# Eight chunk matrices prepared ahead of the last three token tiles of the latent attention, in a one-core encoder block

## The chip, the cores and the metric

One core of a Trainium2 chip runs the whole program. Its engines work side by side and meet at semaphores: TensorE (PE in the rows; PEld is its weight load), VectorE (DVE), ScalarE (ACT), GpSimd (POOL), and SyncE (SP), which here only issues DMAs. The metric is the device time of one execution in microseconds.

## The reference, cut to what matters

One layer over 1024 tokens of width 1024. A single projection `h @ w_in` feeds three head groups; a SwiGLU follows.

```python
hn = rms_norm(x);  proj = hn @ w_in
qkv = silu(causal_depthwise_conv(proj[..., OFF_QKV:OFF_GATE], conv_w))    # 12 tiles of 128 features
gate = proj[..., OFF_GATE:OFF_A]                                          # 4 tiles, silu
# gated delta rule, chunked:
a_low = where(strict, einsum(k_beta, k) * decay, 0)
w, u = triangular_solve(a_low + eye, ...)
# latent attention (MLA):
q_c = rms_norm(c_q @ w_uq);  k_c, v_c = from (c_kv @ w_ukv), k_rope       # rms_norm, then rotary
o_c = chunk_causal_attention(q_c, k_c, v_c)
o_b = multiscale_pool(...)
x = x + concat([o_a, o_b, o_c]) @ w_out
x = x + (silu(gate_f) * up) @ w_down
```

## The kernel before, in words

Each engine has one program, written out by hand in the order in which it runs; engines wait for each other on counters. There is no scheduler: an instruction that waits holds up everything behind it on its engine.

The stage that the diff touches is the projection. It runs over feature tiles `m` = 0 to 21 (128 features by 1024 tokens each). Tiles 6 to 17 (`M_QKV` = 6 on) are the convolved query, key and value tiles, tiles 18 to 21 (`M_GATE` = 18 on) the gates. For each tile PE runs `gemm` (line 2002): 48 matmuls of 128x512, each fp32 operand being split in a high and a low part. Around one tile:

- ACT makes the high part of the weights of tile m+2 (L1163), DVE the low part (`split_lo`, L1471). PE may start tile m when the low part m is there (`raw_used`) and when tile m-2 has been read out of PSUM (`bank_pair_free`, by DVE's convolution `conv`, four operations at L1587 and L1593; for gates by ACT's silu).
- ACT then applies silu to what `conv` left (L1236), and SP stores it.

Two further jobs are threaded through these tiles.

**Token tiles of the latent attention** (t = 0 to 7, 128 tokens each). At the end of tile m in `FRONT_AT`, PE runs `mla_front_of(t)` (L2056, L2058: three matmuls); ACT squares (L1197 to L1200); inside `conv(m)` DVE runs `mla_means(t)` (L1602 to L1607), POOL a power (L963), and DVE `mla_rotate(t)` (L1615 to L1642). One tile later (`BACK_AT`) PE runs `mla_back_of(t)`: eight transposes (L2065, L2066), after waiting for `mla_qk`, which the last operation of `mla_rotate` raises. ACT moves them (`mla_turn`), SP stores them. Before, FRONT is at tiles 6 to 13 and BACK at 7 to 14.

**Chunk matrices of the delta rule** (c = 0 to 7). In the middle of four tiles (`PREP_AT`, two chunks each) PE runs `key_pairs` (L2078, L2087: 32 matmuls); DVE `key_means` and `key_products` (L1649 to L1663) behind that tile's neighbour's `conv`; ACT `prep_exp`; POOL L972 to L978; SP stores them (`keep_prep`). Before, these are tiles 15 to 18. When all are stored, SP loads their diagonal 32x32 blocks into `u_base`, and DVE inverts them in place of rows and columns: `base_inverses`, 62 dependent operations (L1681, L1684), k = 31 down to 1, with the low part of tile 21's weights put in behind k = 24 (`last_split`).

After tile 21 the rounds of the delta rule and the attention begin. SP first loads the second chunk (`qkvf[1]`, L686), decays and keys, moves the pool result to `oT`, then stores the inverse blocks (L696) and loads them back as `N_` (L701). The first round's program is `FIRST_ROUND`. PE's first products are the scores of token tile 7 (L2202), then chunk 0 and chunk 1; ACT squares both chunks' queries (L1265) ahead of the first softmax exponential (L1283). The transposes of `N_` on PE are L2131.

Of the kernel before, what the change touches and what calls it, by code (L numbers as in the profile page):

```python
# [56 lines left out]
def hybrid_block(nc, e_d, a_d, diag_d, n_d, qkv_d, qk_d, x2_d, hid_d, hs_d, wt_d, x, positions, attn_norm, w_in, conv_w, a_log, dt_bias, gdn_out_norm, pool_w, pool_scale,  # L57
# [91 lines left out]
    r = Region(R3_REST)  # L149
    kch = [r.take(f"kch{b}", [P, GDN_HEADS, P]) for b in range(4)]  # L150
    kk_diag = [r.take(f"kk_diag{b}", [P, GDN_HEADS, P]) for b in range(2)]
    gtg = [r.take(f"gtg{b}", [P, GDN_HEADS, P]) for b in range(2)]
    assert r.at <= R3_REST + 17 * 1024
# [110 lines left out]
    with ctx:  # L264
# [160 lines left out]
        def heads_of(m):  # L425
            return m[:, :].unsqueeze(1).broadcast_to([P, 4, P])
# [138 lines left out]
        def _(sp):  # L565
# [65 lines left out]
            for m in range(1, IN_ALL + KEEP_LAG):  # L631
# [18 lines left out]
                if done == M_GATE - 2:  # L650
                    for b in range(2):
                        sp.wait_ge(prep_kept[b], PREP_DMAS * 16 * TT // 2)
                    sp.dma_start(u_base[:, :, :], diag_d.rearrange("q c h i j -> (q c h) i j")).then_inc(u_loaded, 16)
                if done == M_GATE - 1:
                    for s in range(2):
                        sp.wait_ge(qk_kept[s], 2 * 16 * TT // 2)
                    for half in range(2):
                        cols_h = slice(half * BANK, (half + 1) * BANK)
                        sp.dma_start(qh[0:QK, cols_h], qk_halves[0, half, :, :]).then_inc(queries_loaded[half], 16)
                    for half in range(2):  # L660
                        cols_h = slice(half * BANK, (half + 1) * BANK)
                        sp.dma_start(kT[0:QK, :, cols_h], qk_halves[:, 2 + half, :, :].rearrange("h p n -> p h n")).then_inc(kT_loaded, 16)
                    for s in range(2):
                        sp.wait_ge(qkv_kept[s], 16 * QKV_TILES // 2)
                    sp.dma_start(qkvf[0][:, :, :], qkv_d[:, :, 0:P].rearrange("f p n -> p f n")).then_inc(chunk_loaded[0], 16)
# [249 lines left out]
        def _(pool):  # L915
# [45 lines left out]
            for t in range(TT):  # L961
# [4 lines left out]
            pool.wait_ge(mla_front, TT)  # L966
            pool.wait_ge(mid_dve.sem, mid_dve.after("g"))
            for pair in PREP_AT.values():
# [7 lines left out]
                for c in pair:  # L976
                    pool.wait_ge(decay_exp, c + 1)
                    pool.tensor_tensor(pE[c % 2][:, :, :], pE[c % 2][:, :, :], heads_of(le), ALU.mult).then_inc(decay_masked, 1)  # L978
            k_halves = kT[QK:QK + 1, :, :].rearrange("p h (t c) -> p (h t) c", c=P)
# [9 lines left out]
            pool.wait_ge(raw_used, M_GATE + 2)  # L989
            link(pool.memset(n_base[:, :, :], 0.0))  # L990
            pool.memset(n_base[:, :, :].rearrange("p i j -> p (i j)")[:, 0:BASE * BASE:BASE + 1], 1.0).then_inc(filled, 1)


# [131 lines left out]
        def _(act):  # L1125
# [94 lines left out]
            for m in range(M_QKV, IN_ALL):  # L1220
# [23 lines left out]
                if m == M_GATE + 1:  # L1244
# [185 lines left out]
        def _(dve):  # L1430
# [213 lines left out]
            def key_means(c):  # L1644
# [4 lines left out]
                link(dve.tensor_tensor(kk_diag[b][:, :, :], heads_view(ps[:, 6 + b, :]), heads_of(ident), ALU.mult))  # L1649
                link(dve.tensor_reduce(k_ss[b][:, 0, :], kk_diag[b][:, :, :], axis=AX.X, op=ALU.add))  # L1650
# [14 lines left out]
            SPLIT_AT = 24  # L1665

            def last_split():
                m = IN_ALL - 1
                dve.wait_ge(gemm_done, m - 1)
                split_lo(m, m % 2, m % RAW)  # L1670

            def base_inverses():
# [3 lines left out]
                for k in range(BASE - 1, 0, -1):  # L1676
# [10 lines left out]
                    if k == SPLIT_AT:  # L1687
                        last_split()

            for m in range(M_QKV, IN_ALL):  # L1690
                if m < M_GATE or m + 3 < IN_ALL:
                    dve.wait_ge(gemm_done, m + 1)
                if m + 3 < IN_ALL:
                    split_lo(m + 2, m % 2, (m + 2) % RAW)
                if m < M_GATE:
                    conv(m)
# [263 lines left out]
        def _(pe):  # L1960
# [86 lines left out]
            def mla_front_of(t):  # L2047
# [21 lines left out]
            def key_pairs(pair):  # L2069
                for c in pair:  # L2070
                    b = c % 2
                    pe.wait_ge(kch_loaded[c % 4], 16 * (c // 4 + 1))
                    if c == 0:
                        pe.wait_ge(mla_turned, TT)
# [15 lines left out]
            for m in range(M_QKV, IN_ALL):  # L2090
# [11 lines left out]
                if m == M_GATE + 1:  # L2102
                    pe.wait_ge(a_ready, TT)
                    pe.wait_ge(decay_exp, TT)
# [296 lines left out]
```

## Time and profile before

| | us |
|---|---|
| median of 3 runs | 1267.94 (1267.55 to 1269.01) |
| the profiled execution | 1267.8, its span 1266.0 |
| PE busy | 1225.5 (97%) |
| DVE busy | 826.8 (65%) |
| ACT busy | 470.7 (37%) |
| POOL busy | 410.7 (32%) |

In the span, tiles 6 to 21 and what is threaded through them run from about 98 to 318 us, the four rounds of delta rule and attention from 318 to about 525 us, the output projection and the SwiGLU after that. All positions below are microseconds from the start of the span.

A row of the timeline reads: start, duration, engine, line, operation, out<-in with shapes, count, and in brackets how long the engine had been idle and what released it. Rows that are merged span several instructions.

### The profile page before, as it was taken

To read this page: it belongs to the slowest core of one execution; us is meant where nothing else is said; L and a number is where in the kernel's file an instruction comes from. 1 tells how busy PE (TensorE), PEld (TensorE's weight loads), DVE (VectorE), ACT (ScalarE), POOL (GpSimd) and SP (SyncE) were. 2 spreads that over 40 slices of the span, in tenths; PEclk is the share of its full clock that TensorE was granted. 3 is DMA by queue.
4 is the path that set the end of the run, shared out by engine and by line. 5 is a ranking of instruction groups with operands and counts; after the bars stand their busy time and mean duration, and the time that the engine had idled before them with its cause. 6 is when DMAs were issued, how large, how long until landed. Compare 5 with 4: busy or idle time off the path is not lost.

```text
span 1266.0 us, 17440 instructions
## 1 busy us (share of the span) xinstructions
PE 1225.5 (97%) x6188; PEld 1024.7 (81%) x6188; DVE 826.8 (65%) x1261; ACT 470.7 (37%) x776; POOL 410.7 (32%) x371
## 2 busy tenths in 40 slices
PE   6999999999899999899999999999999999999998
PEld 6888777887788888888778888888888887888887
DVE  5546878786566666634675666565566579677776
ACT  5221322441343343323553333333333344344342
POOL 6001111342112222201664656675575456100000
PEclk9998999999899999999999999999999999999999
DMA  7411343535822221032414665653667349584544
GB/s 232 124 43 34 87 130 108 163 126 158 258 86 69 72 62 50 1 126 91 133 51 150 211 208 170 210 202 118 196 233 265 108 144 311 181 261 144 175 126 174
DMA packets 190886, 183.17 MB, mean 145 GB/s; under 512 B 19598, under 2 KB 146908, under 8 KB 190812
## 3 DMA queue, kind: packets, MB, share of 16 engines
q1 hardware_dynamic: 190688, 182.16, 45.4%
q8 instruction: 44, 0.72, 0.2%
q14 instruction: 30, 0.25, 0.1%
q10 hardware_dynamic: 124, 0.04, 0.0%
HBM read 124.50 MB, written 56.62 MB: 143 GB/s over the span
## 4 chain that ended last, share of the span: by engine, by line
PE 77%; DVE 11%; issue 4%; ACT 3%; POOL 3%; DMA 2%; ACTq 0%; SPq 0%; DVEq 0%; POOLq 0%
PE ps L2355 30%; PE ps L2360 14%; PE ps L2002 11%; PE ps L2126 5%; PE ps L2266 5%; PE ps L2233 2%; PE ps L2202 2%; PE ps L2221 1%; PE ps L1980 1%; DVE stage L1593 1%; DVE wop_lo L1872 1%; POOL mla_sc L963 1%; DVE xop L1856 1%; DVE row_stat L1804 1%; PE ps L2131 1%
## 5 line engine op out<-in xcount | busy, mean ns | idle before, releaser
L2355 PE MATMUL ps<-xop,wop_hi 128*128 128x512 f32 x1232 | 379.8, 390 | 1.7 <-DVE wop_lo L1872 1.0
L2355 PEld LDWEIGHTS ps<-xop,wop_hi 128*128 128x128 f32 x1232 | 230.8, 188 | 51.0 <-issue 2.3
L2355 PE MATMUL ps<-xop,wop_lo 128*128 128x512 f32 x616 | 239.7, 389 | 0.0
L2360 PE MATMUL ps<-dop,wop_hi 128*128 128x512 f32 x440 | 136.1, 390 | 2.3 <-DVE x L1954 2.2
L2355 PEld LDWEIGHTS ps<-xop,wop_lo 128*128 128x128 f32 x616 | 115.6, 188 | 24.2
L1872 DVE TENSOR_TENSOR wop_lo<-w_sumS,wop_hi 128x512 fp32r<-128x512 f32 (+1 forms) x104 | 88.8, 856 | 67.0 <-ACT wop_hi L1351 67.0
L1872 DVE TENSOR_TENSOR wop_lo<-w_pair,wop_hi 128x512 fp32r<-128x512 f32 (+1 forms) x76 | 86.0, 1133 | 36.1 <-ACT wop_hi L1351 36.0
L2002 PE MATMUL ps<-act_hi,w_hi 128*128 128x512 f32 x320 | 104.2, 407 | 0.2 <-DVE stage L1593 0.2
L1954 DVE TENSOR_TENSOR x<-x,ps 128x512 f32<-128x512 f32 x112 | 76.5, 683 | 37.2 <-PE ps L2360 37.2
L2002 PE MATMUL ps<-act_lo,w_hi 128*128 128x512 f32 x320 | 99.6, 393 | 0.0
L2360 PEld LDWEIGHTS ps<-dop,wop_hi 128*128 128x128 f32 x440 | 82.1, 188 | 21.5 <-DVE wop_lo L1872 3.0
L2002 PE MATMUL ps<-act_hi,w_lo 128*128 128x512 f32 x320 | 99.5, 392 | 0.0
L2360 PE MATMUL ps<-dop,wop_lo 128*128 128x512 f32 x220 | 85.7, 389 | 0.0
L1351 ACT ACTIVATE wop_hi<-w_sumS 128x512 fp32r<-128x512 f32 (+1 forms) x104 | 63.2, 610 | 57.6 <-PE ps L2355 42.5
L2002 PEld LDWEIGHTS ps<-act_hi,w_hi 128*128 128x128 f32 x320 | 60.4, 191 | 16.2 <-issue 4.7
L2002 PEld LDWEIGHTS ps<-act_lo,w_hi 128*128 128x128 f32 x320 | 60.7, 190 | 13.0
L2002 PEld LDWEIGHTS ps<-act_hi,w_lo 128*128 128x128 f32 x320 | 60.7, 190 | 12.9
L1351 ACT ACTIVATE wop_hi<-w_pair 128x512 fp32r<-128x512 f32 (+1 forms) x76 | 46.4, 611 | 60.9 <-PE ps L2355 48.2
L1471 DVE TENSOR_TENSOR w_lo<-raw,w_hi 128x1024 fp32r<-128x1024 f32 x20 | 27.0, 1349 | 55.8 <-ACT w_hi L1163 55.8
L1067 POOL TENSOR_TENSOR w_sumS<-w_pair 128x512 f32<-128x512 f32 (+1 forms) x26 | 33.8, 1300 | 65.0 <-DVE wop_lo L1872 50.3
L2360 PEld LDWEIGHTS ps<-dop,wop_lo 128*128 128x128 f32 x220 | 41.3, 188 | 8.6
L1593 DVE SCALAR_TENSOR_TENSOR stage<-ps,cols,stage 128x1023 f32<-128x1023 f32 (+2 forms) x36 | 46.0, 1279 | 0.7
(315 smaller groups left out, 2288.3 us busy)
## 6 DMA issues: line engine op xcount, KB each, us to landing
w_pair<-in_w_gate_up SPq DMA_DIRECT2D x44, 512.0 KB, 5.3
hidden<-up SPq DMA_DIRECT2D x22, 512.0 KB, 3.0
wd_rows<-in_w_down SPq DMA_DIRECT2D x22, 512.0 KB, 5.4
raw<-in_w_in SPq DMA_DIRECT2D x21, 512.0 KB, 4.3
wd_raw<-down_sums SPq DMA_DIRECT2D x12, 768.0 KB, 8.5
down_sums<-wd_rows SPq DMA_DIRECT2D x33, 256.0 KB, 2.6
wd_raw<-in_w_down SPq DMA_DIRECT2D x9, 768.0 KB, 7.4
qkv_kept<-qkv_st SPq DMA_DIRECT2D x12, 512.0 KB, 5.3
```

The lines of the kernel that those rows point to most:

```text
L1067: pool.tensor_tensor(s1, a21, a22, ALU.add).then_inc(sums_ready, 1)
L1351: act.activation(wop_hi[q % RING][:, 0:kh, :], src, ACT.Copy).then_inc(wop_high, 1)
L1471: dve.tensor_tensor(w_lo[slot][:, :, :], raw[rawslot][:, :, :], w_hi[slot][:, :, :].bitcast(f32), ALU.subtract).then_inc(raw_used, 1)
L1593: op = dve.scalar_tensor_tensor(dst[:, d:SEQ], src[:, 0:SEQ - d], tap(3 - d), dst[:, d:SEQ], ALU.mult, ALU.add)
L1872: dve.tensor_tensor(wop_lo[q % RING][:, 0:kh, :], src, wop_hi[q % RING][:, 0:kh, :].bitcast(f32), ALU.subtract).then_inc(wop_ready, 1)
L1954: dve.tensor_tensor(part, part, bank, ALU.add).then_inc(added, 1)
L2002: last = pe.matmul(ps[0:rows, pair + h, :], w[:, k, 0:rows], a[:, k, h * BANK:(h + 1) * BANK], start=(k == 0 and w is whi and a is a_hi), ...
L2126: last = pe.matmul(ps[:, out_bank, h * P:(h + 1) * P], lhs(h), rhs(h), start=True, stop=True)
L2202: pe.matmul(ps[:, 4 + h, 0:n], qh[0:QK, t * P:(t + 1) * P], kT[0:QK, ds(i, 1), h * BANK:h * BANK + n].rearrange("p a n -> p (a n)"), start ...
L2266: last = pe.matmul(ps[:, op_pair[t] + h, :], o, w[:, k, h * BANK:(h + 1) * BANK], start=(k == 0 and len(parts) == 2 and w is w_out_hi), st ...
L2355: last = pe.matmul(ps[:, bank, :].rearrange("p (t n) -> p t n", n=P), w[:, k, :], a[:, k, :, :], start=(p in ("P1", "P2", "P7") and k == 0 ...
L2360: last = pe.matmul(ps[:, bank, :], w[:, k, :], a[:, k, :], start=(p in ("P1", "P2", "P7") and k == 0 and w is wop_hi[s] and a is hi), stop ...
```

## The change

The chunk matrices move three tiles ahead, to tiles 12 to 15. The token tiles 0 to 4 keep their places (FRONT at 6 to 10), and token tiles 5, 6 and 7 come behind the chunk matrices: FRONT at 16, 17 and 18, BACK at 17, 18 and 19. Since tile 18 has no `conv`, the DVE part of token tile 7 is put into `base_inverses`, together with the low part of tile 20's weights, behind k = 20; the low part of tile 21's comes behind k = 8. `base_inverses` follows `conv(17)` directly. The pool's matmuls and moves go from behind tile 19 to behind tile 20, the loads of the attention's queries and keys from the end of the SP program's pass 17 to that of pass 19. Buffers of the chunk matrices move to another region, since `cT` is still read, and `kk_diag` becomes one buffer instead of two.

```diff
-        M_PREP = M_QKV + 9
+        M_PREP = M_QKV + 6
+        BEFORE_PREP = 5
-        FRONT_AT = {M_FRONT + t: t for t in range(TT)}
-        BACK_AT = {M_FRONT + 1 + t: t for t in range(TT)}
+        FRONT_AT = {M_FRONT + t if t < BEFORE_PREP else M_PREP + 4 + t - BEFORE_PREP: t for t in range(TT)}
+        BACK_AT = {m + 1: t for m, t in FRONT_AT.items()}
...
-                        sp.wait_ge(mla_front, TT)
...
                 if done == M_GATE - 2:
                     for b in range(2):
                         sp.wait_ge(prep_kept[b], PREP_DMAS * 16 * TT // 2)
+                    sp.wait_ge(raw_used, M_GATE + 1)
                     sp.dma_start(u_base[:, :, :], ...)
-                if done == M_GATE - 1:
+                if done == M_GATE + 1:
                     # queries and keys of the attention: qh, kT
...
-            SPLIT_AT = 24
-            def last_split():
-                m = IN_ALL - 1
+            SPLITS_AT = {20: IN_ALL - 2, 8: IN_ALL - 1}
+            def split_between(m):
                 dve.wait_ge(gemm_done, m - 1)
                 split_lo(m, m % 2, m % RAW)
+                if m - 2 in FRONT_AT:
+                    mla_means(FRONT_AT[m - 2])
+                    mla_rotate(FRONT_AT[m - 2])
...
-                    if k == SPLIT_AT:
-                        last_split()
-            for m in range(M_QKV, IN_ALL):
+                    if k in SPLITS_AT:
+                        split_between(SPLITS_AT[k])
+            for m in range(M_QKV, M_GATE):
...
                 if t >= 2:
                     pe.wait_ge(mla_turned, t - 1)
+                if t == BEFORE_PREP:
+                    pe.wait_ge(a_ready, TT)
+                    pe.wait_ge(decay_exp, TT)
...
-                if m == M_GATE + 1:
-                    pe.wait_ge(a_ready, TT)
-                    pe.wait_ge(decay_exp, TT)
+                if m == M_GATE + 2:
                     pe.wait_ge(pw_loaded, (POOL_GROUPS + 2) * 16)
                     pe.wait_ge(mla_turned, TT)
```

POOL's powers of token tiles 5 and 6, the fill of `n_base`, and the power of token tile 7 follow its chunk work in that order; ACT moves the pool result in its pass 20 instead of 19.

How DVE's program stands inside `base_inverses`. Before, at the place where the weights' low part is put in (`w_lo_108` is tile 21's; `solve_tmp` and `n_base` are the inversion):

```order
L1681 TENSOR_TENSOR solve_tmp<-u_base,n_base 128x175
L1684 TENSOR_TENSOR n_base<-n_base,solve_tmp 128x25x7
L1681 TENSOR_TENSOR solve_tmp<-u_base,n_base 128x192
L1684 TENSOR_TENSOR n_base<-n_base,solve_tmp 128x24x8
L1471 TENSOR_TENSOR w_lo_108<-raw_110,w_hi_106 128x1024
L1681 TENSOR_TENSOR solve_tmp<-u_base,n_base 128x207
L1684 TENSOR_TENSOR n_base<-n_base,solve_tmp 128x23x9
L1681 TENSOR_TENSOR solve_tmp<-u_base,n_base 128x220
```

In the changed program, where the first of the two low parts is put in (`w_lo_107` is tile 20's, `mla_sc` and `qk_91` belong to token tile 7):

```order
L1688 TENSOR_TENSOR solve_tmp<-u_base,n_base 128x240
L1691 TENSOR_TENSOR n_base<-n_base,solve_tmp 128x20x12
L1476 TENSOR_TENSOR w_lo_107<-raw_109,w_hi_105 128x1024
L1607 TENSOR_REDUCE mla_sc_100<-qk_sq_93 128x4
L1608 TENSOR_REDUCE mla_sc_100<-qk_sq_93 128x4
L1609 TENSOR_SCALAR mla_sc_100<-mla_sc_100,tok_sc_67 128x4
L1610 TENSOR_SCALAR mla_sc_100<-mla_sc_100,tok_sc_67,kr_ss 128x4
L1612 TENSOR_SCALAR mla_sc_100<-mla_sc_100 128x8
L1620 TENSOR_SCALAR mla_sc_100<-mla_sc_100,tok_sc_67 128x4
L1622 TENSOR_SCALAR mla_sc_100<-mla_sc_100,tok_sc_67 128x4
L1626 TENSOR_TENSOR qk_91<-ps,mla_sc_100 128x384
L1628 TENSOR_TENSOR qk_91<-ps,mla_sc_100 128x4x64
```

The inversion now stops behind k = 20 (20x12) for the low part and for the means and the rotation of token tile 7, seventeen operations, of which the first nine stand here; before, it stopped once, for one low part.

How PE's program stands between tiles 19 and 20. Before (L2002 is `gemm`, L2109 the pool's matmuls):

```order
L2002 MATMUL ps<-act_hi,w_hi_106 128x512 x2
L2002 MATMUL ps<-act_lo,w_hi_106 128x512 x2
L2002 MATMUL ps<-act_hi,w_lo_108 128x512 x2
L2109 MATMUL ps<-pz,pw 128x512 x4
L2002 MATMUL ps<-act_hi,w_hi_105 128x512 x2
L2002 MATMUL ps<-act_lo,w_hi_105 128x512 x2
L2002 MATMUL ps<-act_hi,w_lo_107 128x512 x2
```

In the changed program (L2006 is `gemm`, L2072 and L2073 are the transposes of token tile 7):

```order
L2006 MATMUL ps<-act_lo,w_hi_106 128x512 x2
L2006 MATMUL ps<-act_hi,w_lo_108 128x512 x2
L2072 MATMUL ps<-ident,qk_91 96x128
L2073 MATMUL ps<-ident,qk_91 96x128
L2072 MATMUL ps<-ident,qk_91 96x128
L2073 MATMUL ps<-ident,qk_91 96x128
L2072 MATMUL ps<-ident,qk_91 96x128
L2073 MATMUL ps<-ident,qk_91 96x128
L2072 MATMUL ps<-ident,qk_91 96x128
L2073 MATMUL ps<-ident,qk_91 96x128
L2006 MATMUL ps<-act_hi,w_hi_105 128x512 x2
```

Between these two tiles the pool's matmuls have gone, and the eight transposes of token tile 7 have come, which wait for DVE's last rotation operation.

## Rows read from the trace of the kernel before

**Rows 1.** Waits of PE, 90 to 345 us: us in total, times, longest.

```profile
PE ps L2126 <- DMA qkvf<-qkv_kept: 2.5, 1, 2.5
```

**Rows 2.** Timeline of PE at tile 9 and the start of tile 10.

```profile
140.84 1.03 PE L2002 MATMUL ps<-act_hi,w_hi 128*128 128x512 f32 x2
...
152.16 0.27 PE L2065 MATMUL ps<-ident,qk 128*96 128x128 f32 x1
...
153.03 1.46 PE L2056 MATMUL ps<-wuq,cT 128*128 128x384 f32 x4
...
154.78 1.03 PE L2002 MATMUL ps<-act_hi,w_hi 128*128 128x512 f32 x2
```

**Rows 3.** Timeline of DVE beside tile 9, with token tile 3.

```profile
140.38 1.22 DVE L1471 TENSOR_TENSOR w_lo<-raw,w_hi 128x1024 fp32r<-128x1024 f32 x1 [2.14 <-ACT w_hi L1163]
...
144.16 0.55 DVE L1602 TENSOR_REDUCE mla_sc<-qk_sq 128x4 f32<-128x384 f32 x1
...
147.52 0.23 DVE L1615 TENSOR_SCALAR mla_sc<-mla_sc,tok_sc 128x4 f32<-128x4 f32 x1 [0.64 <-POOL mla_sc L963]
...
150.64 0.28 DVE L1642 TENSOR_TENSOR qk<-rot 128x128 f32<-128x128 f32 x1
150.84 1.27 DVE L1593 SCALAR_TENSOR_TENSOR stage<-ps,cols,stage 128x1021 f32<-128x1021 f32 x1
154.26 1.23 DVE L1471 TENSOR_TENSOR w_lo<-raw,w_hi 128x1024 fp32r<-128x1024 f32 x1 [2.14 <-ACT w_hi L1163]
```

**Rows 4.** Timeline of PE: first matmuls of tile 15 and of tile 19.

```profile
223.18 0.70 PE L2002 MATMUL ps<-act_hi,w_hi 128*128 128x512 f32 x2 [0.21 <-DVE stage L1593]
...
281.33 0.61 PE L2002 MATMUL ps<-act_hi,w_hi 128*128 128x512 f32 x2
```

**Rows 5.** Chain of waits, one gemm without interruption: start, us, what.

```profile
232.47 10.89 PE ps L2002 x48
```

**Rows 6.** Timeline of DVE: end of the chunk stretch, then the inversion.

```profile
272.89 2.06 DVE L1471 TENSOR_TENSOR w_lo<-raw,w_hi 128x1024 fp32r<-128x1024 f32 x1
...
288.96 1.22 DVE L1471 TENSOR_TENSOR w_lo<-raw,w_hi 128x1024 fp32r<-128x1024 f32 x1
299.74 0.21 DVE L1681 TENSOR_TENSOR solve_tmp<-u_base,n_base 128x31 f32<-128x31 f32 x1 [9.56 <-DMA u_base<-blocks_kept]
...
304.74 1.22 DVE L1471 TENSOR_TENSOR w_lo<-raw,w_hi 128x1024 fp32r<-128x1024 f32 x1
...
309.28 0.42 DVE L1681 TENSOR_TENSOR solve_tmp<-u_base,n_base 128x247 f32<-128x247 f32 x1
...
324.14 0.48 DVE L1710 MEMSET S<- 128x512 f32 x1
...
324.81 1.22 DVE L1804 TENSOR_REDUCE row_stat<-ps 128x1 f32<-128x1024 f32 x1
```

**Rows 7.** Chain of waits behind tile 21: start, us, what.

```profile
317.61 6.55 DMA qkvf<-qkv_kept
...
324.83 1.28 ACT L1283
...
327.39 1.11 PE ps L2221 x4
...
337.12 0.67 PE ps L2221 x4
```

**Rows 8.** Timeline of PE: first transposes of the inverse blocks.

```profile
336.39 0.66 PE L2131 MATMUL ps<-ident,N 128*128 128x128 f32 x4 [0.75 <-DMA N<-inverse_kept]
```

**Rows 9.** Four stretches: us, busy PE, PEld, DVE, ACT, POOL, PEclk, DMA, GB/s.

```profile
96.40:103.30 6.90, 6.90 (x21) 5.64 (x22) 6.69 (x11) 0.00 (x0) 0.00 (x0) 0.51 0.18 54
317.61:345.20 27.59, 22.68 (x132) 20.17 (x133) 14.82 (x42) 9.68 (x15) 4.49 (x4) 0.81 0.87 272
338.80:342.20 3.40, 3.40 (x18) 3.40 (x18) 0.00 (x0) 0.49 (x1) 0.00 (x0) 0.50 1.01 411
372.00:522.00 150.00, 138.21 (x1101) 125.85 (x1099) 100.43 (x215) 59.23 (x125) 35.86 (x30) 1.00 0.20 59
```

More of the change, by code:

```diff
@@ L148, in hybrid_block @@
     assert r.at <= SBUF_END, r.at - SBUF_END
-    r = Region(R3_REST)
+    r = Region(R2 + 48 * 1024)
     kch = [r.take(f"kch{b}", [P, GDN_HEADS, P]) for b in range(4)]
-    kk_diag = [r.take(f"kk_diag{b}", [P, GDN_HEADS, P]) for b in range(2)]
-    gtg = [r.take(f"gtg{b}", [P, GDN_HEADS, P]) for b in range(2)]
-    assert r.at <= R3_REST + 17 * 1024
+    r = Region(R2 + 60 * 1024)
+    kk_diag = r.take("kk_diag", [P, GDN_HEADS, P])
+    gtg = [r.take("gtg0", [P, GDN_HEADS, P]), Region(R2 + 44 * 1024).take("gtg1", [P, GDN_HEADS, P])]
     r = Region(R3 + 24 * 1024)
@@ L662, in _ @@
                         sp.dma_start(kT[0:QK, :, cols_h], qk_halves[:, 2 + half, :, :].rearrange("h p n -> p h n")).then_inc(kT_loaded, 16)
+                if done == M_GATE - 1:
                     for s in range(2):
@@ L960, in _, with mla_power @@
             pool.tensor_tensor(lat_rstd, lat_ms, half_neg[:, :], ALU.pow).then_inc(lat_ready, 1)
-            for t in range(TT):
+            def mla_power(t):
                 pool.wait_ge(mla_ms, t + 1)
@@ L964, in _ @@
                                    ALU.pow).then_inc(mla_pow, 1)
-            pool.wait_ge(mla_front, TT)
+            for t in range(BEFORE_PREP):
+                mla_power(t)
             pool.wait_ge(mid_dve.sem, mid_dve.after("g"))
@@ L978, in _ @@
                     pool.tensor_tensor(pE[c % 2][:, :, :], pE[c % 2][:, :, :], heads_of(le), ALU.mult).then_inc(decay_masked, 1)
+            mla_power(BEFORE_PREP)
+            mla_power(BEFORE_PREP + 1)
+            pool.wait_ge(raw_used, M_GATE + 2)
+            link(pool.memset(n_base[:, :, :], 0.0))
+            pool.memset(n_base[:, :, :].rearrange("p i j -> p (i j)")[:, 0:BASE * BASE:BASE + 1], 1.0).then_inc(filled, 1)
+            mla_power(TT - 1)
             k_halves = kT[QK:QK + 1, :, :].rearrange("p h (t c) -> p (h t) c", c=P)
@@ L988, in _ @@
             pool.wait_ge(mask_rows, 2)
-            pool.wait_ge(raw_used, M_GATE + 2)
-            link(pool.memset(n_base[:, :, :], 0.0))
-            pool.memset(n_base[:, :, :].rearrange("p i j -> p (i j)")[:, 0:BASE * BASE:BASE + 1], 1.0).then_inc(filled, 1)
             for c_ in gg:
@@ L1648, in key_means @@
                     dve.wait_ge(key_len, c - 1)
-                link(dve.tensor_tensor(kk_diag[b][:, :, :], heads_view(ps[:, 6 + b, :]), heads_of(ident), ALU.mult))
-                link(dve.tensor_reduce(k_ss[b][:, 0, :], kk_diag[b][:, :, :], axis=AX.X, op=ALU.add))
+                link(dve.tensor_tensor(kk_diag[:, :, :], heads_view(ps[:, 6 + b, :]), heads_of(ident), ALU.mult))
+                link(dve.tensor_reduce(k_ss[b][:, 0, :], kk_diag[:, :, :], axis=AX.X, op=ALU.add))
                 dve.tensor_scalar(k_ss[b][:, 0, :], k_ss[b][:, 0, :], EPS, None, ALU.add).then_inc(key_ss, 1)
@@ L1686, in base_inverses @@
                     done += 2
-                    if k == SPLIT_AT:
-                        last_split()
-            for m in range(M_QKV, IN_ALL):
[L1691 to L1696, printed above, removed]
+                    if k in SPLITS_AT:
+                        split_between(SPLITS_AT[k])
+            for m in range(M_QKV, M_GATE):
+                dve.wait_ge(gemm_done, m + 1)
+                split_lo(m + 2, m % 2, (m + 2) % RAW)
+                conv(m)
                 if m + 1 in PREP_AT:
@@ L2073, in key_pairs @@
                     if c == 0:
-                        pe.wait_ge(mla_turned, TT)
+                        pe.wait_ge(mla_turned, BEFORE_PREP)
                     if c >= 2:
@@ L2101, in _ @@
                     mla_front_of(FRONT_AT[m])
-                if m == M_GATE + 1:
-                    pe.wait_ge(a_ready, TT)
-                    pe.wait_ge(decay_exp, TT)
+                if m == M_GATE + 2:
                     pe.wait_ge(pw_loaded, (POOL_GROUPS + 2) * 16)
```

1 line of the change is left out of this document (added).

## The prediction, made before the changed kernel was run

> **What bounds the kernel now.** I read the busy shares first, then PE's waits, then the chain of waits, then the timelines of PE and DVE side by side. PE is busy 1225.5 of 1266.0 us, so I ask where it is not. Through the projection, 98 to 318 us, it is never idle but for 0.21 us ahead of tile 15 [rows 4]. So nothing that is moved within this stretch can be won there; it can only be lost. Its longest single wait behind the projection is 2.5 us for a DMA, the second chunk of the convolved tiles [rows 1], and the 27.6 us of the entry into the rounds hold 22.68 busy us, at a mean granted clock of 0.81 [rows 9]. That is the one place near the change with something to give.
>
> What the reader is to see in the timelines is how near DVE stands behind PE. With a token tile beside it, PE takes 154.78 - 140.84 = 13.94 us for a tile, and DVE 154.26 - 140.38 = 13.88 us [rows 2, 3]. Of the latter, 2.15 us are a loop through ACT: `conv` ends at 152.11, ACT runs its silu and the high part, and only then comes DVE's next low part at 154.26. DVE ends the rotation at 150.92, which is 10.54 us behind its low part, and PE wants it at 152.16 [rows 2, 3]. A lateness of over about 1.2 us on DVE thus reaches PE.
>
> **What the block solve's move can bring.** Before, the inversion runs from 299.74 to 324.14, that is 6.5 us beyond the end of tile 21 at 317.6 [rows 6, 7]. Now it ends ahead of tile 21's end (worked out below). What does this free? The chain behind tile 21 goes through the DMA of the second chunk (6.55 us), ACT's square of it, a table load at 324.83 and the exponential, to PE's transposes at 327.39 [rows 7]. The reduction on DVE that the exponential also needs ran from 324.81 to 326.03 [rows 6], beside the table load, which ended at 326.11. Without DVE's lateness the exponential would start at the same moment: what is late next is ACT, behind the same DMA, whose issue waits for tile 21 now as before. The other thing freed is the store and reload of the inverse blocks. SP can issue the store once the DMAs ahead of it are issued, some 2 us earlier. PE waited 0.75 us for the reload before its transposes at 336.39 [rows 8], but the next transposes, at 337.12, wait for the exponential of token tile 6, on the chain [rows 7]; ACT's move of the former comes behind that exponential too. So it is worth between 0 and 0.75 us; I take 0, since the chain has no step of it.
>
> **What the new order costs on PE.** PE's work is the same, all instructions are there again: only stalls count. I chase PE and DVE with the durations of before.
>
> - *Tile 12.* The chunk stretch begins three tiles earlier, at 223.18 - 3 x 13.94 = 181.36. DVE gains 0.06 us a tile on PE and has had three tiles fewer to do it; PE waited for DVE's convolution there already [rows 4]. So 0.2 us later: 181.56.
> - *The chunk tiles 12 to 15* are tiles 15 to 18 of before, work and waits alike: 281.33 - 223.18 = 58.15 us for PE [rows 4], so tile 16 starts at 239.7. DVE ends its last chunk products 288.96 - 223.18 = 65.78 us behind the start of the stretch [rows 4, 6]: 247.3, or 7.6 us into tile 16. Before, this cost nothing, as no convolution followed. Now three do.
> - *Tile 17.* Tile 16's 48 matmuls take 10.9 us [rows 5], the front of token tile 5 154.78 - 153.03 = 1.75 us [rows 2]: PE could start tile 17 at 252.3. It needs `conv(15)`. DVE does the low part of tile 17 (1.22 us, as the one at 288.96; the 2.06 us of that at 272.89 fell beside POOL's chunk work [rows 6]) and four operations of 1.28 us each [rows 3]: 247.3 + 6.3 = 253.65, and PE starts at 253.8. Stall 1.5 us; with a low part of 2.06 us it would be 2.3.
> - *Back of token tile 5.* DVE's next low part is 2.15 us on, at 255.8, its rotation ends 10.54 us behind that, at 266.35. Tile 17 is through at 253.8 + 11.0 = 264.8. Stall 1.6 us, to 266.4. `conv(16)` ends 11.73 us behind 255.8, at 267.55.
> - *Tile 18* starts 2.62 us on (back and front) at 269.0 and is through at 280.3 (11.32 us [rows 2]). DVE's low part is at 267.55 + 2.15 = 269.7, its rotation ends at 280.2: no stall. `conv(17)` ends at 281.4. Tile 19: from 283.0 to 294.3.
> - *Back of token tile 7.* The inversion starts at 281.4; its blocks are there, since SP loads them behind the store of tile 16's silu (about 269), and POOL's fill follows the low part of tile 19, 270.9, and the power of token tile 6. So it starts beside tile 19, not beside tile 18. Down to k = 20 with one low part took 309.28 - 299.74 = 9.54 us [rows 6]: 290.95. Means, POOL's power and rotation took 150.92 - 144.16 = 6.76 us [rows 3], with a `conv` operation in POOL's shadow that there is none of here; nothing else can move up. So 297.7. PE wants it at 294.3: stall 3.4 us.
>
> The rest hides: k = 19 to 1 take 324.14 - 309.28 = 14.9 us, with the second low part 16.0 us, so DVE is free at 313.7, and tile 21 ends at about 324. The low part of tile 21 is there at about 309.5, beside tile 20. Queries and keys of the attention, issued after the last transposes are moved (about 300) and stored, need until about 315 and have 9 us to spare. The pool's result is moved in tile 21's time. The sum of stalls is 0.2 + 1.5 + 1.6 + 3.4 = 6.7 us, less 0.3, as tile 17 behind a stall runs in 11.0 us and not 11.32: **6.4 us**.
>
> **The clock.** An idle PE has a second price in this trace. The granted clock stood at 0.51 of full speed (about 1.2 of 2.4 GHz) from 96.4 to 103.3, at 0.50 from 338.8 to 342.2, and low for part of the entry, behind the 2.5 us wait [rows 1, 9]. In the rounds proper, 372 to 522, PE is idle 11.8 us in many small gaps and the clock stays at 1.00 [rows 9]. One solid gap of 3.4 us is longer than that of 2.5 us which a fall followed, so I count on one fall there, and on none behind the gaps of 1.5 and 1.6 us. A low stretch of 3.4 us costs 1.7 us of dense work at most, one of 6.9 us 3.4 us, less what of it lies in the gap. I take 2.4 us, between the two, and keep 0 and 3.4 as ends.
>
> The fall at 338.8 came right behind two groups of transposes with short gaps, at 336.39 and 337.12 [rows 7, 8]; both long stalls foreseen here are followed by eight transposes. The Trainium skill, "TensorE: Matmul & The Clock Gate", section "Part 4: PE-mode transpose", says that transposes do not count as a busy PE in the way matmuls do. That rule speaks against this change: by it the quiet behind tile 19 is 3.4 + 0.9 = 4.3 us and the one behind tile 17 2.5 us, and both could bring the clock down; the sum would then be that of the second fall below. By the 372 to 522 stretch, which also holds transposes, it need not.
>
> So: 1267.8 (the profiled execution; 0.14 us under the median) + 6.4 + 2.4 = **1276.6 us**.
>
> **Rivals.**
> - *The stalls come, the clock holds* (20%): 1267.8 + 6.4 = 1274.2. For it: 11.8 us of gaps in the rounds without a fall. Against it: those are many and short.
> - *A second fall*, behind the 1.6 us gap and the transposes that follow it (12%): another 1.7 to 3.4 us, 1279.1. For it: PE was 0.75 us idle shortly ahead of the fall at 338.8 [rows 8], which needs less than this gap.
> - *Faster: the entry was held by DVE after all* (10%). Were DVE's 6.5 us the true hold, the entry could lose its 4.9 idle us and the low clock's share, 0.19 x 27.6 = 5.2 us, 10.1 in all, and 1267.8 + 6.4 - 10.1 = 1264.1. It decides once it is worth more than 6.4 us. Against it: the exponential could not start before 326.11 for ACT's own reasons.
> - *No change*, as DVE catches up through its ACT loop and the inversion is started early enough (5%): 1267.8.
>
> That leaves 53% for the forecast, whose own range is 1275.2 to 1278.2. The range that holds 8 in 10 reaches from the clock that holds, with stalls somewhat smaller, to the second fall: 1272.5 to 1279.5. A measurement of this kernel can tell 0.2%, 2.5 us, from no change. Faster by more: 10%. Within it: 6%. Slower: 84%.
>
> **What would show it.** PE's waits should name DVE's rotation twice (about 1.6 and 3.4 us) and `conv` once (1.5 us) between 250 and 300, and PEclk should drop just behind the last of them. Tile 21 should end near 324 to 327, the wait for the chunk's DMA stand at about 2.5 us as before, and the entry take 27 to 28 us. The prediction is wrong if PE has no wait of over 1 us behind tile 19, or if the entry is shorter by over 2 us.

## The result, and the profile of the changed kernel

The changed kernel takes 1276.88 us (median of 4 executions, 1275.88 to 1277.29), the kernel before beside it 1268.2 us. The ratio is 1.0065, 95% interval 1.0052 to 1.0078: slower by 8.7 us. The profiled execution took 1277.05 us, its span 1275.3, 9.3 us longer than that of before. Timed once more, later, the same kernel had 1277.63 us beside 1268.35, ratio 1.0072 (1.0057 to 1.0086). The ratios here and below are estimated from all executions of both kernels and not from the two medians, and they can differ from the quotient of the medians by up to 0.0008, no more than half the width of their intervals.

PE's waits come first. The columns are us in total, times, longest; the view goes from tile 12 to the rounds.

```profile
PE ps L2072 <- DVE qk L1647: 4.8, 3, 3.2
PE ps L2131 <- DMA qkvf<-qkv_kept: 1.8, 1, 1.8
PE ps L2006 <- DVE stage L1598: 1.1, 2, 0.9
PE ps L2136 <- DMA N<-inverse_kept: 1.1, 1, 1.1
```

The first and third groups had only 0.21 us in the projection before [rows 4]; the second is that of [rows 1]. The wait for the second chunk is 1.8 us instead of 2.5, as the chunk landed 6.02 us behind its issue instead of 6.55. The timeline of PE shows where the others lie: tile 12, tile 17, and the backs of token tiles 5, 6 and 7.

```profile
180.61 0.70 PE L2006 MATMUL ps<-act_hi,w_hi 128*128 128x512 f32 x2 [0.20 <-DVE stage L1598]
...
252.92 0.70 PE L2006 MATMUL ps<-act_hi,w_hi 128*128 128x512 f32 x2 [0.94 <-DVE stage L1598]
...
265.52 0.31 PE L2072 MATMUL ps<-ident,qk 128*96 128x128 f32 x1 [1.44 <-DVE qk L1647]
...
279.85 0.32 PE L2072 MATMUL ps<-ident,qk 128*96 128x128 f32 x1 [0.19 <-DVE qk L1647]
...
297.20 0.31 PE L2072 MATMUL ps<-ident,qk 128*96 128x128 f32 x1 [3.21 <-DVE qk L1647]
```

DVE beside it: the low part of tile 17 behind the last chunk products, that of tile 18, the end of token tile 5's rotation, the first step of the block solve, and then the low part of tile 20 and token tile 7 inside the solve.

```profile
246.41 1.22 DVE L1476 TENSOR_TENSOR w_lo<-raw,w_hi 128x1024 fp32r<-128x1024 f32 x1
...
254.92 1.23 DVE L1476 TENSOR_TENSOR w_lo<-raw,w_hi 128x1024 fp32r<-128x1024 f32 x1 [2.14 <-ACT w_hi L1168]
...
265.18 0.28 DVE L1647 TENSOR_TENSOR qk<-rot 128x128 f32<-128x128 f32 x1
...
280.91 0.20 DVE L1688 TENSOR_TENSOR solve_tmp<-u_base,n_base 128x31 f32<-128x31 f32 x1
...
289.31 1.22 DVE L1476 TENSOR_TENSOR w_lo<-raw,w_hi 128x1024 fp32r<-128x1024 f32 x1
...
293.74 0.23 DVE L1620 TENSOR_SCALAR mla_sc<-mla_sc,tok_sc 128x4 f32<-128x4 f32 x1 [1.75 <-POOL mla_sc L966]
...
296.86 0.28 DVE L1647 TENSOR_TENSOR qk<-rot 128x128 f32<-128x128 f32 x1
...
323.69 0.48 DVE L1714 MEMSET S<- 128x512 f32 x1 [10.80 <-PE ps L2006]
```

Each wait of PE ends where a row of DVE ends: 265.46 and 297.14 are the ends of the two rotations. The last row shows the solve hidden: DVE stood idle for 10.80 us ahead of tile 21's end, where before it came 6.5 us behind it [rows 6]. But nothing came of it, as ACT shows behind tile 21:

```profile
323.55 1.02 ACT L1247 ACTIVATE sgT<-ps 128x1024 f32<-128x1024 f32 x1 [9.77 <-PE ps L2006]
...
329.59 0.63 ACT L1270 ACTIVATE kd<-qkvf 128x512 f32<-128x512 f32 x1 [4.49 <-DMA qkvf<-qkv_kept]
330.24 1.28 ACT L1288 ACT_TABLE_LOAD   x1
331.53 1.11 ACT L1288 ACTIVATE probs<-ps,row_stat 128x1024 f32<-128x1024 f32 x1
```

DMA, square, table load, exponential: these are the steps of [rows 7], in the same order and almost as long. From tile 21's end to the first round's product with the state it took 37.96 us, and 37.17 before. The mean granted clock over this window was 0.82, and 0.86 before. The row of the changed kernel (us, then busy PE, PEld, DVE, ACT, POOL, granted clock, DMA share, GB/s):

```profile
323.55:361.51 37.96, 31.88 (x189) 28.00 (x190) 13.04 (x29) 14.22 (x24) 4.52 (x4) 0.82 0.68 215
```

So of the 9.3 us, 5.9 are there by tile 21's end (323.55 against 317.6). That is 6.9 us of waits, counted from start to start of the tiles, less 1.0 that the early stretch of [rows 9] gave back, since in this execution it was half as long at the low clock: the front of token tile 4 starts at 165.97 here and at 166.97 before. 0.8 come at the entry, 0.6 at one wait of the down projection of the SwiGLU (1.11 against 0.57 us), and 2.0 in the last 30 us, where DVE waited 2.70 us for ACT. The last did not return in the next profile of the same kernel, so I count it to that execution.

### The profile page after: what moved, and what is told of

Same layout as the page of the kernel before. It is cut to its first block, busy times and chain, and to the rows that moved or that the text cites. A ratio compares the mean times of both kernels' runs of the same rounds, so it can differ in the third digit from the quotient of the medians.

```text
span 1275.3 us, 17436 instructions
## 1 busy us (share of the span) xinstructions
PE 1227.7 (96%) x6188; PEld 1024.6 (80%) x6188; DVE 826.4 (65%) x1261; ACT 470.5 (37%) x776; POOL 410.2 (32%) x371
## 4 chain that ended last, share of the span: by engine, by line
PE 69%; DVE 15%; issue 6%; POOL 3%; ACT 3%; DMA 2%; SPq 1%; ACTq 0%; DVEq 0%; POOLq 0%
PE ps L2360 30%; PE ps L2365 12%; PE ps L2006 6%; PE ps L2131 5%; PE ps L2271 5%; DVE stage L1598 3%; PE ps L2238 2%; PE ps L2207 2%; PE ps L1984 1%; DVE wop_lo L1876 1%; DVE w_lo L1476 1%; PE ps L2226 1%; DVE stage L1592 1%; POOL mla_sc L966 1%; DVE xop L1860 1%
## 5 line engine op out<-in xcount | busy, mean ns | idle before, releaser
L2006 PE MATMUL ps<-act_hi,w_hi 128*128 128x512 f32 x320 | 103.6, 405 | 1.1 <-DVE stage L1598 1.1
L2006 PE MATMUL ps<-act_lo,w_hi 128*128 128x512 f32 x320 | 99.1, 391 | 0.0
L2006 PE MATMUL ps<-act_hi,w_lo 128*128 128x512 f32 x320 | 99.1, 391 | 0.0
L2006 PEld LDWEIGHTS ps<-act_hi,w_hi 128*128 128x128 f32 x320 | 59.8, 189 | 17.3 <-issue 6.0
L2006 PEld LDWEIGHTS ps<-act_lo,w_hi 128*128 128x128 f32 x320 | 60.5, 189 | 12.9
L2006 PEld LDWEIGHTS ps<-act_hi,w_lo 128*128 128x128 f32 x320 | 60.4, 189 | 12.7
L1808 DVE TENSOR_REDUCE row_stat<-ps 128x1 f32<-128x1024 f32 (+7 forms) x32 | 24.2, 757 | 34.8 <-PE ps L2211 34.6
```

The source lines that it names most:

```text
L2006: last = pe.matmul(ps[0:rows, pair + h, :], w[:, k, 0:rows], a[:, k, h * BANK:(h + 1) * BANK], start=(k == 0 and w is whi and a is a_hi), ...
```

## The experiments

**The changed kernel again** (twice, once with a profile alone, once timed).

> The changed kernel as it is, profiled a second time, to see which parts of its trace belong to the program and which to one execution. If everything that I read is the program's: the waits in front of token tile 5's and 7's second half are again 1.44 and 3.2 us, tile 21's product ends at 323.5 us from the start, the stretch behind tile 21 runs 27.6 us to the first gemm, the clock there falls for about 7 us, and a wait of 1.4 us on VectorE stands 18 us before the end. If the clock's stretches (3.4 or 6.8 us) and the wait near the end are one execution's: the stalls return to 0.1 us, but the low stretches behind the one-column products and behind tile 21 come out at another length, or the wait at the end is gone, and the profiled execution's time differs from 1277.05 us by 1 to 3 us.

> The changed kernel once more, timed beside the kernel before: how often TensorE's clock falls behind the gap of 3.2 us. In the first profile of it the clock stayed at full speed there, in the second it fell for one stretch of 3.4 us. If the fall is a matter of where the gap lies against the clock's own windows, this profile shows either, the waits themselves are again 0.94, 1.44 and 3.2 us, and single times spread by some 2 us about 1277. If the fall were the rule in the first place, this profile shows it too, and if the second profile was an exception, it is absent here.

The waits are the program's: all three profiles have 0.91 to 0.94, 1.43 to 1.44 and 3.16 to 3.21 us at the three places. The clock is not. The same stretch, 294 to 310, in the first, second and third profile (us, then busy PE, PEld, DVE, ACT, POOL, granted clock, DMA share, GB/s):

```profile
294.00:310.00 16.00, 12.80 (x59) 10.42 (x60) 14.97 (x40) 4.00 (x5) 4.66 (x4) 1.00 0.46 121
```

```profile
294.00:310.00 16.00, 12.81 (x55) 10.46 (x54) 14.37 (x39) 3.23 (x4) 5.29 (x5) 0.89 0.34 93
```

```profile
294.00:310.00 16.00, 12.84 (x49) 10.54 (x49) 14.97 (x41) 3.23 (x4) 4.64 (x4) 0.79 0.42 108
```

The same gap brought the clock down to 1.2 GHz for none, about 3.4 and about 6.8 us. From the end of the gap (297.20, 298.13, 297.29) to tile 21's end (323.55, 326.00, 326.48) it took 26.35, 27.87 and 29.19 us: the fall costs 0, 1.5 and 2.8 us, 1.4 in the mean. The low stretches behind tile 21 moved about in the same way: the first profile had its second one from 343.5 to 350.3, the second profile from 359.4 to 362.8. The clocks of the other executions fit this mean. The nine executions of the changed kernel had a mean granted clock of 0.9917, the 90 of the kernel before that ran beside the kernels of this section 0.9928. By my estimate that is 0.0011 x 2 x 1277 = 2.8 us more at half clock, worth at most 1.4 us of dense work.

**VectorE's part of token tile 7 four steps earlier.**

```diff
-            SPLITS_AT = {20: IN_ALL - 2, 8: IN_ALL - 1}
+            SPLITS_AT = {24: IN_ALL - 2, 8: IN_ALL - 1}
```

> The changed kernel with VectorE's part of token tile 7 put four steps of the block solve earlier (behind step 24 instead of step 20). My theory (TensorE waits in front of token tile 7's second half for VectorE, which is in the solve, and what is lost there reaches the end one for one): VectorE's rotation ends at 293.6 us instead of 297.1, TensorE wants it at 293.9, so the wait of 3.2 us falls to 0 to 0.3 us, tile 21 ends at 320.1 us, and the time is 3.2 to 3.5 us less than the changed kernel's, about 1273.5 us. Rival (the gap costs nothing of itself because the DMAs at the entry, or the second chunk, are what the end waits for): less than 1 us gained, 1276 to 1277. Rival (the clock falls behind a gap only where it is longer than 3 us, and one of the low stretches at the entry came from it): 5.9 us gained, 1271.

Measured: 1271.54 us (12 executions), ratio to before 1.0029 (1.0020 to 1.0038). The wait of 3.2 us is gone and tile 21 ends at 320.90. The clock in the same stretch:

```profile
294.00:310.00 16.00, 16.00 (x69) 11.95 (x68) 14.90 (x37) 5.26 (x6) 4.65 (x4) 1.00 0.56 142
```

The gain is 5.3 to 6.1 us against the two medians of the changed kernel, and 4.6 to 5.5 us by the ratios, which take out what the kernel before did at the same time. My theory put it at the length of the gap, 3.2 to 3.5 us; with the 1.4 us of clock above it is 4.9. The excess is 1 to 2.6 us, and the intervals of the two ratios together are about 2 us wide to each side, so these times alone do not prove a second price. The three profiles show it directly: the gap costs its own length and, in two of three, a low clock on top. The time is close to the 1271 of my second rival, which put a low stretch at the entry down to the gap. I can't show that: behind tile 21 the low stretches add up to 10.2 us in this profile and to 13.7, 10.2 and 10.2 us in the three of the changed kernel.

**The same part six steps later.**

```diff
-            SPLITS_AT = {20: IN_ALL - 2, 8: IN_ALL - 1}
+            SPLITS_AT = {14: IN_ALL - 2, 8: IN_ALL - 1}
```

> The changed kernel with VectorE's part of token tile 7 put six steps of the block solve later (behind step 14 instead of step 20). Theory: VectorE's rotation ends 5.3 us later, at 302.4 us, the gap on TensorE grows from 3.5 to 8.8 us, tile 21 ends at 328.9 us, and the time is 1276.9 + 5.3 = 1282.2 us if the gap costs its own length alone. If TensorE's clock falls behind a gap of that length, as it did not behind the one of 3.5 us, the windows behind it show a granted clock of 0.50 over some 3.4 us or more of busy time, at the price of about 2.4 us on top: 1284.6 us. Rival (the end of the stretch is set by transfers or by VectorE's end of the solve, which do not move): 1277 to 1279 us.

Measured: 1282.57 us (4 executions), 1.0111 (1.0096 to 1.0125) of before. PE:

```profile
303.93 0.45 PE L2072 MATMUL ps<-ident,qk 128*96 128x128 f32 x1 [8.67 <-DVE qk L1647]
```

The wait grew by 5.46 us. The granted clock was low from 298.3 to 308.5, so that it was low as PE came back: it took 28.53 us from there to tile 21's end, 2.2 more than the shortest of the three above. The time rose by 4.9 to 5.7 us. The number is thus the one that I expected if the clock held, while the clock did fall: the price of the gap of 3.2 us already holds a fall in two of three profiles, and no more than the added length can be told in the difference.

**Most of the block solve left out of the kernel before** (steps 23 to 2; its inverses are wrong by them).

```diff
-                for k in range(BASE - 1, 0, -1):
+                for k in [*range(BASE - 1, SPLIT_AT - 1, -1), 1]:
```

> The kernel before with 22 of the block solve's 31 steps (k = 23 to 2, all of those that stand behind the last tile's split) left out, so that its inverses are wrong by those steps. It prices what the change was meant to hide. Theory (the stretch behind tile 21 is held by the second chunk's load, the square on ScalarE and the exponential behind it, not by VectorE's solve): the time stays within 0.8 us of the kernel before, 1267.4 to 1268.2 us; the most that can go is the 0.75 us wait for the reload of the inverses. Rival (VectorE's solve up to 324.8 us, or the store and reload of the inverses behind it, holds the stretch): 3 to 7 us less, 1261 to 1265 us.

Measured: 1268.56 us (11 executions) beside 1267.96, ratio 0.9997 (0.9987 to 1.0007). DVE was idle 11.57 us before tile 21's end, and the entry went as before:

```profile
317.38 0.48 DVE L1710 MEMSET S<- 128x512 f32 x1 [11.57 <-PE ps L2002]
...
324.89 0.69 DVE L1737 TENSOR_TENSOR attn<-ps,E 128x512 f32<-128x512 f32 x1 [4.01 <-DMA E<-decay_kept]
```

So the thing that the change hides was worth nothing, and this is shown, not argued: a kernel without most of it is no faster.

**GpSimd's masks ahead of the key lengths** (with the four steps earlier kept).

```diff
                 for c in pair:
+                    pool.wait_ge(decay_exp, c + 1)
+                    pool.tensor_tensor(pE[...], pE[...], heads_of(le), ALU.mult).then_inc(decay_masked, 1)
+                for c in pair:
                     pool.wait_ge(key_ss, c + 1)
                     pool.tensor_tensor(k_len[:, c, :], k_ss[...], half_pos, ALU.pow).then_inc(key_len, 1)
-                for c in pair:
-                    # the two masks
```

> k24, and in GpSimd's program the two decay masks of a pair put ahead of the two key lengths. In k24 VectorE waits 1.96 to 1.98 us for the second thing GpSimd does (the mask), four times, once in each pair of chunks; the exponentials that the mask needs are done before the key sums that the lengths need. Theory (VectorE's lateness behind the last pair is what TensorE waits for in front of tile 17 and in front of token tile 5's second half, 1.5 and 1.6 us from start to start): VectorE's products of the last pair end 2.0 us earlier, the wait in front of tile 17 is gone, 1.1 us is left in front of token tile 5's second half, and the time is 2.0 us under k24: 1269.5 us. Rival (what TensorE waits for there is the split and the tile itself, not the lateness): 1271 to 1272 us, and the same two waits of 0.94 and 1.44 us.

Measured: 1268.65 us (11 executions), 2.9 under the kernel with the four steps earlier alone (3.7 by the ratios), 8.2 to 9.0 under the changed one; ratio to before 1.0 (0.9991 to 1.0009). So with its waits mended the changed order takes what the kernel before takes, which says a second time that the hidden solve brings nothing. Both waits are gone, not one and a half. DVE shows what I had missed; first the kernel it starts from, the first product of each pair, then this one:

```profile
195.56 0.69 DVE L1667 TENSOR_TENSOR pA<-ps,pE 128x512 f32<-128x512 f32 x1 [1.97 <-POOL pE L982]
...
211.76 0.69 DVE L1667 TENSOR_TENSOR pA<-ps,pE 128x512 f32<-128x512 f32 x1 [1.98 <-POOL pE L982]
...
244.13 0.69 DVE L1667 TENSOR_TENSOR pA<-ps,pE 128x512 f32<-128x512 f32 x1 [1.96 <-POOL pE L982]
```

```profile
193.90 0.69 DVE L1667 TENSOR_TENSOR pA<-ps,pE 128x512 f32<-128x512 f32 x1
...
208.57 0.69 DVE L1667 TENSOR_TENSOR pA<-ps,pE 128x512 f32<-128x512 f32 x1
...
238.15 0.69 DVE L1667 TENSOR_TENSOR pA<-ps,pE 128x512 f32<-128x512 f32 x1
```

PE's key products, the start of each pair, lie 14.47 us apart in both (186.91 and 201.38 in the first). DVE's pairs lay 16.19 us apart and now 14.7 to 14.9. It fell back 1.7 us in each pair, three times over. The 2 us wait for the mask was thus not paid once, at the end, as I had taken it, but in each pair, and the lateness that reached tile 17 was its sum: against PE's key products of the same pair, DVE's last pair came 5.0 us sooner than in the kernel of the first fence, where I had expected 2.0.

**The entry in another order, on the kernel before.**

```diff
+        AT_ENTRY = [AT_ENTRY[i] for i in (0, 2, 3, 6, 1, 5, 4, 7, 8)]
```

> The kernel before with the first round's entry in another order on all engines (chunk 0's start, last scores, chunk 0's products and transposes, and only then chunk 1's start), so that the first exponential on ScalarE stands ahead of the square that waits for the second chunk's load. Theory: in the kernel before VectorE is in the block solve until 324.1 us and its row statistics end at 326.0 us, so the first exponential, at 326.1 us, can't start earlier; only TensorE's wait for the load is filled with transposes, and the reload of the inverses, which stands behind the solve, comes to be waited for: 1266.5 to 1268.2 us, within 0.12% of the kernel before. Rival (the load alone holds the entry, and the solve doesn't even with the load out of the way): 2 us or more less, 1266 us or under.

Measured: 1268.11 us (11 executions, 1266.14 to 1273.01), ratio 1.0003 (0.9993 to 1.0013). As the theory had it, ACT's table load came at once and the exponential waited for DVE, which was in the solve:

```profile
318.08 1.28 ACT L1285 ACT_TABLE_LOAD   x1
324.72 1.11 ACT L1285 ACTIVATE probs<-ps,row_stat 128x1024 f32<-128x1024 f32 x1 [5.36 <-DVE row_stat L1806]
```

But PE's wait was not filled with transposes: it waited 4.76 us for DVE's product with the decay matrix, which stands behind the solve and the row statistics on DVE, instead of 2.5 us for the DMA.

**The same order with the solve hidden and the blocks stored early** (on the kernel with the masks ahead; SP's four stores stand ahead of its wait for tile 21).

> fix, with the same new order of the entry as ebef, and the store of the solved blocks issued ahead of the wait for the last gate tile. Here the solve is over before the last tile (at about 309 us), so neither it nor the inverses' reload is in the way. Theory (what the change prepared is worth something only when the load of the second chunk no longer stands ahead of the first exponential): the exponential starts about 5 us behind the last tile's product instead of 8.5, TensorE's 2.5 us wait is filled, the wait of 0.9 to 1.1 us for the inverses goes, and the time is 2 to 3 us under fix: 1266.5 to 1267.5 us. Rival (TensorE's own work at the low clock sets that stretch): less than 1 us under fix, 1268.5 to 1269.5 us.

Measured: 1268.41 us (11 executions, 1265.36 to 1272.9), ratio 0.9992 (0.9984 to 1.0001), 0.2 under the one without by the medians and 1.0 by the ratios, which is within their intervals: my 2 to 3 us did not come. The exponential ran 3.68 us behind tile 21's end instead of 8.20, and it was of no use, since PE stood before its transposes:

```profile
326.56 1.97 PE L2138 MATMUL ps<-ident,qkvf 128*128 128x128 f32 x8 [4.44 <-DVE attn L1743]
```

```profile
325.82 0.69 DVE L1743 TENSOR_TENSOR attn<-ps,E 128x512 f32<-128x512 f32 x1 [4.11 <-DMA E<-decay_kept]
```

DVE had waited 4.11 us for the decay matrix `E`. I had looked only at the load that the chain named; a second one, issued right behind it, lands 0.7 us after it. The wait for the inverses is gone.

The single times say more than the median. The five executions with a mean granted clock of 0.995 or 0.996 took 1265.36 to 1266.65 us, the six with 0.992 or 0.993 took 1268.41 to 1272.9. The profiled one, 1272.9, is the slowest of them, with 13.7 us at the low clock behind tile 21. The median here, and in the next kernel, mostly tells how many executions caught the low clock.

**The scaling of the key matrix on GpSimd** (on top of that).

> est, with the second of VectorE's two products of a chunk (the scaling of the key matrix by norm and beta, 0.7 to 1.05 us each) given to GpSimd behind the lengths. Theory: VectorE is another 1.4 us or more less late behind the last pair, so TensorE's wait in front of token tile 5's second half, 1.1 us in fix, falls to 0 to 0.3 us: 0.8 to 1.1 us under est, 1265.5 to 1266.5 us, under the kernel before by 0.1 to 0.2%. Rival (GpSimd, which takes 1.27 us where VectorE takes 0.7, makes the next key products or the stores late): no gain or a loss against est, with a new wait of TensorE on the matrix that GpSimd now writes.

Measured: 1269.45 us (12 executions, 1265.96 to 1272.0), 1.0002 (0.9991 to 1.0013): nothing gained. There was no wait left for it to remove, as the masks had removed all of them; its premise, 1.1 us left over, was the error above.

**Loads in the order in which they are wanted.** First `E` and the second chunk, the rest behind the latter's landing:

```diff
+            sp.dma_start(E_[0]...)
             sp.dma_start(qkvf[1]...)
+            sp.dma_start(E_[1]...)
+            sp.wait_ge(chunk_loaded[1], 16)
             # A_[0], A_[1], pooled tile, inverses
```

> est, and in SyncE's program the first chunk's decay matrix is loaded ahead of the second chunk, and the loads of the key matrices and the move of the pooled tile wait until the second chunk has landed. In est the new order only moved TensorE's wait: 4.44 us for VectorE, which waited 4.11 us for the decay matrix, since five loads and a move issued within 3 us all land 6 to 8 us after their issue. Theory (the entry is held by transfers that share the same bytes a second, 320 to 370 GB/s in those slices): with 1.28 MB ahead of the rest the decay matrix lands 3 to 4 us behind the last tile's product and the second chunk about 5 us, TensorE's wait shrinks from 4.4 to 1 to 2 us, and the time falls by 2 to 3 us, to 1265.5 to 1266.5 us, if the clock does not take it back. Rival (a load's landing time is its own latency, not its share of the bytes): the second chunk still lands 6 us behind its issue and the time stays at 1268 to 1269 us.

Measured: 1267.33 us (12 executions), 0.9991 (0.9983 to 1.0), 1.1 under the kernel with the blocks stored early by the medians. By the ratios (0.9992 and 0.9991) the two are equal within their intervals, so this gain is not shown. The wait of 4.44 us became 0.23 and 0.98: `E`, issued ahead of everything, landed in 2.7 us instead of 7.2, as the theory of shared bytes has it, though the chunk itself still took 6.4 us to land (the rival's number). A new wait took up most of it:

```profile
320.64 1.09 PE L2140 MATMUL ps<-ident,qkvf 128*128 128x128 f32 x8 [0.23 <-DVE attn L1745]
...
323.15 1.16 PE L2135 MATMUL ps<-qkvf 128*128 128x128 f32 x8 [0.98 <-DMA qkvf<-qkv_kept]
...
332.95 1.12 PE L2140 MATMUL ps<-ident,N 128*128 128x128 f32 x4 [3.12 <-DMA N<-inverse_kept]
```

**The pooled tile's move ahead of the key matrices.**

> first, with the move of the pooled tile issued ahead of the key matrices behind the second chunk's landing, and the reload of the inverses ahead of the second key matrix. In first the second chunk and the decay matrix came early enough (waits of 0.98 and 0.23 us in place of 2.2 to 4.4), but TensorE then waited 3.12 us for the inverses, whose reload stands behind the move (they lie in the same bytes). Theory (each wait removed at the entry hands over to the next load in SyncE's order): the move lands some 2 us earlier, the reload is issued at about 327.5 us instead of 330.1, the wait of 3.12 us falls to 0.5 to 1 us, and the time is 2 to 2.5 us under first: about 1265 us, under the kernel before by 0.15 to 0.3%. Rival (ScalarE's and TensorE's exchange over probabilities sets that stretch): no more than 0.5 us is gained, 1267 us.

Measured: **1265.59 us** (11 executions), ratio to the kernel before 0.9981 (0.9972 to 0.9990), so 2.4 to 2.8 us faster than it and some 11 to 12 faster than the changed kernel. The wait went only from 3.12 to 2.29 us: the two halves of the move took 6.1 us from the first issue to the last landing behind the key matrices and 5.9 us ahead of them, and the reload was issued at 330.17, 13.1 us behind tile 21's end instead of 13.8. The wait for the second chunk grew from 0.98 to 1.39 us at the same time, and from tile 21's end to the product with the state it took 35.5 us instead of 35.7. The traces thus explain 0.2 of the 1.7 us between the two medians, and the intervals of the two ratios (0.9991 and 0.9981) overlap: that this last step is a gain by itself is not shown. What is shown is that the kernel with all the steps is faster than the kernel before. PE, and the window from tile 21's end to the same product as above:

```profile
333.22 0.66 PE L2140 MATMUL ps<-ident,N 128*128 128x128 f32 x4 [2.29 <-DMA N<-inverse_kept]
```

```profile
317.04:352.57 35.53, 28.64 (x189) 24.39 (x190) 13.05 (x29) 14.22 (x24) 4.55 (x4) 0.90 0.63 215
```

35.53 us instead of 37.17, and 28.64 busy us of PE instead of 30.39: between these two profiles the gain is that the same matmuls ran at the full clock for longer. The other executions agree: the mean granted clock of the 11 was 0.9953, that of the 15 of the kernel before beside them 0.9928. That is an estimated 6.3 us less at half clock, worth up to 3.1 us of dense work, as much as the whole gain. Which of the waits kept the clock from falling was not taken apart.

## Why the prediction was right, and where it was not

*What bounds the kernel: right.* "Nothing that is moved within this stretch can be won there; it can only be lost."

*The block solve's move is worth 0: right,* by the changed kernel's ACT rows and by the kernel without most of the solve. A detail of it was off: SP began to store 5.2 us behind tile 21's end, 1.4 us sooner than before, but its four issues took 7.5 us of SP's time instead of 6.6, and the reload stood behind them. PE waited 1.06 us for it instead of 0.75.

*The stalls on PE, 6.4 us: right in place and in size, 0.5 us too small in the sum.* Foreseen were starts at 181.56, 253.8, 266.4 and 297.7; they came at 180.61, 252.92, 265.52 and 297.20. Counted from the start of tile 12, since this execution was ahead by 1.0 us before it, the last three were foreseen 72.2, 84.8 and 116.1 us on and came 72.3, 84.9 and 116.6 us on. Waits of 1.5, 1.6 and 3.4 us were foreseen and stand as 0.94, 1.44 and 3.21 in the rows. The first is the farthest off, and it is the row that falls short: it counts from the modelled end of the matmul before, while the start came within 0.1 us of where a stall of 1.5 put it. Foreseen as no stall was the back of token tile 6, where PE waited 0.19 us for DVE's rotation and started 0.4 us late; this is most of what the sum lacks. That DVE falls back by 1.7 us in each pair was in the sum, since I had carried the stretch over whole, but I did not see it, and so mis-sized what mending it would bring.

*The clock, 2.4 us: right mechanism, mean too high, and not in the profile it was meant for.* I had counted on one fall behind the longest gap. In the profile of the result there was none. In three profiles the price was 0, 1.5 and 2.8 us, mean 1.4, and taking the gap away gave 1 to 2.6 us more than its length, with the uncertainty told above. The prediction's reading of the fall at 338.8 also left out an idle time of PE right ahead of it, 0.69 us before the matmuls at 338.46, where it waited for ACT. No fall followed the 1.4 us gap in any of the five profiles that have it, although eight transposes stand behind it. The Trainium skill, "TensorE: Matmul & The Clock Gate", section "Part 4: PE-mode transpose", by which transposes don't count as a busy PE in the way matmuls do, would have let me expect one there; no run here shows that it mattered.

*The sum* came to 1276.6 against 1276.88: 6.9 us of waits where 6.4 were foreseen, some 1.4 of clock in the mean where 2.4 were. About 0.4 us of the 8.7 is left; the reload and the entry have room for it, but no run takes it apart. The total is nearer than the terms are, and that part is luck: the waits were 0.5 us too small and the clock 1.0 us too large, and the one makes up for half of the other.

*The signs.* The waits behind tiles 16, 17 and 19 and what they waited for came as said. Tile 21 ended at 323.55, just ahead of the 324 to 327 foreseen, the wait for the chunk was 1.8 us and not 2.5, the entry was 0.8 us longer than before, so about 28.4 us and not 27 to 28, and the clock did not drop behind the longest wait in that profile.

## What to carry to other kernels

Before moving work to hide it, leave it out: that one kernel would have shown that the block solve cost nothing where it stood. When a helper engine's period is longer than that of the engine it serves, a small wait inside the period is paid at every turn, and shows only where the slack is used up, tiles later; compare the spacing of the same instruction on both engines. And a wait on a DMA that is removed hands over to the next transfer in issue order, so list all that are wanted soon before reordering.

## What the runs showed of the hardware

- The same gap of 3.2 us on TensorE, in the same program, went with no low clock, with about 3.4 us of it and with about 6.8 us, at a cost of 0, 1.5 and 2.8 us. A single profile thus does not tell whether a gap costs clock.
- Seven transfers that SyncE issued within 5 us behind tile 21 shared some 320 to 345 GB/s from 319 to 325 us and landed 6.2 to 8.9 us after their issue, in the order of issue, in the kernel with the masks ahead: 6.2 us for the chunk of 768 KB, 6.5 us for a matrix of 256 KB. A matrix of 256 KB issued ahead of the chunk landed in 2.7 us, and two issued only when the chunk had landed in 2.6 and 2.9 us.
- Four stores of 128 KB each took 7.6 us to issue on SyncE behind those transfers, and 2.7 us when issued some 8 us ahead of them.
- The eleven executions of the kernel with the early stores fell into two groups, 1265.4 to 1266.7 us and 1268.4 to 1272.9 us, and the group went with the mean granted clock, 0.995 to 0.996 against 0.992 to 0.993.
